# Residual rows copied out of the x units onto partitions 64 to 127, and attention probabilities kept in the area of the turned keys

### What is the reference?

```python
def reference(x, attn_norm_w, w_in, ..., w_out, ffn_norm_w, w_gate, w_up, w_down):
    xn = rms_norm(h_res, attn_norm_w[l])
    proj = jnp.einsum('bsd,de->bse', xn, w_in[l])      # q, k, v, gate_b, gate_c, hc
    ...
    q = rope(rms_norm(q, q_norm_w[l]), cos, sin)
    k = rope(rms_norm(k, k_norm_w[l]), cos, sin)
    attn = diff_attention(q, k, v, lam)                # softmax(half 0) - lam * softmax(half 1), chunk mask
    attn = rms_norm(attn, subln_w[l], SUBLN_EPS) * (1.0 - lam_init)
    conv = gate_b * causal_depthwise_conv(gate_c * hc, conv_w[l])
    mixed = jnp.concatenate([attn.reshape(b, s, ATTN_WIDTH), conv], axis=-1)
    h_res = h_res + jnp.einsum('bse,ed->bsd', mixed, w_out[l])
    fn = rms_norm(h_res, ffn_norm_w[l])
    g = jnp.einsum('bsd,df->bsf', fn, w_gate[l])
    u = jnp.einsum('bsd,df->bsf', fn, w_up[l])
    return h_res + jnp.einsum('bsf,fd->bsd', jax.nn.silu(g) * u, w_down[l])
```

### Which lines change?

The own load of the residual rows, its input and its semaphore go. `x_rows` units hold the core's own 64 rows on partitions 0 to 63 of their first tile, so ScalarE copies them from there, 64 x 512 at each of the four X units, into `resid`, which now lies on partitions 64 to 127 of the first half of `cv` (under it, on partitions 0 to 63, are `bottom` and `wide`). `add_resid` adds the upper PSUM half and then the lower one straight to `resid`; the O and D blocks have no `copy_bottom` any more. The second half of `cv` stays a place for weights to the end. The probabilities move to the area `kt`, laid out by pairs of heads, so that the two places of `rot` are free for weights from `DONE["H0.1"]` (the keys are turned), and the two of `kt` only from `DONE["X3"]`; before, `kt` was free from the end of the scores (H1.3) and `rot` from `DONE["X3"]`. The matmuls that read the probabilities read them in four pieces of 128 columns. The diff, with little context and without the signature of `build`:

```diff
--- before.py
+++ after.py
@@ -94,6 +94,10 @@
+COPIED = [b for b in BLOCKS if b[0] not in "OD"]
+COPY_NTH = {b: n for n, b in enumerate(COPIED)}
+
+
 def last_of(b):
@@ -122,13 +126,13 @@
 PLACES += [("qq", n, 0, UNIT_OF["Q1.0"]) for n in range(2)]
-PLACES += [("cv", 0, 0, UNIT_OF["Q1.0"]), ("cv", 1, 0, UNIT_OF["O1.0"])]
+PLACES += [("cv", 0, 0, UNIT_OF["Q1.0"]), ("cv", 1, 0, UNITS)]
 PLACES += [("res", 0, DONE["K3"], UNITS)]
 PLACES += [("khi", 0, KT, UNIT_OF["B0.0"]), ("khi", 1, DONE["C0.2"], UNITS)]
-PLACES += [("kt", n, AFTER_SCORES, UNITS) for n in range(2)]
+PLACES += [("rot", n, DONE["H0.1"], UNITS) for n in range(2)]
 PLACES += [("qq", n, AFTER_SCORES, UNIT_OF["G1.0"]) for n in range(2)]
 PLACES += [("khi", 0, DONE["X3"], UNITS)]
-PLACES += [("rot", n, DONE["X3"], UNITS) for n in range(2)]
+PLACES += [("kt", n, DONE["X3"], UNITS) for n in range(2)]
@@ -266,11 +270,12 @@
     rot_a = at("rot_a", rot, [P, 2, ST, NB])
-    a_t = at("a_t", rot, [P, ST, HEADS, OWN])
-    a_lo = at("a_lo", rot, [P, ST, HEADS, OWN], F32R)
-    a_hi = at("a_hi", rot + 8 * K, [P, ST, HEADS, OWN], F32R)
     k_t = at("k_t", kt, [P, HEADS, SEQ])
+
+    a_parts = at("a_parts", kt, [P, HP, 2, ST, 2 * OWN])
+    a_rounded = at("a_rounded", kt, [P, HP, 2, ST, 2 * OWN], F32R)
+    a_t, a_lo, a_hi = a_parts[:, :, 0, :, :], a_rounded[:, :, 0, :, :], a_rounded[:, :, 1, :, :]
@@ -298,7 +303,7 @@
     z = [at(f"z{n}", o, [P, HEADS, OWN]) for n, o in enumerate([own_area + 2 * n * K for n in range(3)] + [mix_area + 2 * K])]
-    resid = at("resid", cv + 8 * K, [OWN, D])
+    resid = at("resid", cv, [P, D])[OWN:P, :]
     staged = at("staged", res, [P, PACK_B])
@@ -351,7 +356,7 @@
     s_first = [sem(f"first_tiles_loaded{n}") for n in range(4)]
-    s_resid = sem("resid_loaded")
+    s_xown = sem("own_x_rows_kept")
     s_last = [sem(f"last_tiles_loaded{n}") for n in range(UK)]
@@ -618,10 +623,10 @@
             def copy_bottom(b):
-                n = NTH[b]
+                n = COPY_NTH[b]
                 act.wait_ge(s_used, DONE[last_of(b)])
                 if n >= 2:
-                    act.wait_ge(s_evac, n - 1)
+                    act.wait_ge(s_evac, NTH[COPIED[n - 2]] + 1)
                 act.activation(bottom[:, n % 2, :], bank[OWN:P, BANK[b], :], ACT.Copy).then_inc(s_bottom, 1)
@@ -646,9 +651,9 @@
             def a_round(half):
-                heads = slice(half * HEADS // 2, (half + 1) * HEADS // 2)
-                act.wait_ge(s_at, heads.stop // 2)
-                act.activation(a_hi[:, :, heads, :], a_t[:, :, heads, :], ACT.Copy).then_inc(s_ahi, 1)
+                pairs = slice(half * HP // 2, (half + 1) * HP // 2)
+                act.wait_ge(s_at, pairs.stop)
+                act.activation(a_hi[:, pairs, :, :], a_t[:, pairs, :, :], ACT.Copy).then_inc(s_ahi, 1)
@@ -708,6 +713,9 @@
                 raw = w_raw[place(f"X{m}")][:, :].rearrange("p (t d) -> p t d", t=ST)[:, :, d]
+                if p % 2 == 0:
+                    act.activation(resid[:, m * NB:(m + 1) * NB], w_raw[place(f"X{m}")][0:OWN, 0:NB],
+                                   ACT.Copy).then_inc(s_xown, 1)
                 act.activation(rows_hi[p % 2][:, :, :], raw, ACT.Copy).then_inc(s_rhi, 1)
@@ -749,10 +757,6 @@
             for b in range(DB):
-                copy_bottom(f"O{b}")
-                if b == 0:
-
-                    act.dma_start(resid[:, :], x_own).then_inc(s_resid, 16)
                 resid_square(b)
@@ -775,13 +779,6 @@
             hid_out(FB - 1)
-            for b in range(DB - 1):
-                copy_bottom(f"D{b}")
-
-            act.wait_ge(s_odd, 1)
-            act.wait_ge(s_evac, NTH[f"D{DB - 2}"])
-            act.activation(bottom[:, NTH[f"D{DB - 1}"] % 2, :], bank[OWN:P, BANK[f"D{DB - 1}"], :],
-                           ACT.Copy).then_inc(s_bottom, 1)
@@ -839,8 +836,8 @@
             def add_bottom(dst, b):
-                dve.wait_ge(s_bottom, NTH[b] + 1)
-                dve.tensor_tensor(dst, bank[0:OWN, BANK[b], :], bottom[:, NTH[b] % 2, :], ALU.add).then_inc(s_evac, 1)
+                dve.wait_ge(s_bottom, COPY_NTH[b] + 1)
+                dve.tensor_tensor(dst, bank[0:OWN, BANK[b], :], bottom[:, COPY_NTH[b] % 2, :], ALU.add).then_inc(s_evac, 1)
@@ -870,14 +867,13 @@
                 dve.wait_ge(s_aturn, p + 1)
-                dst = a_t[:, :, 2 * p:2 * p + 2, :].rearrange("p t h q -> p t (h q)")
-                dve.tensor_tensor(dst, bank[:, COMB_BANK, :].rearrange("p (t c) -> p t c", t=ST),
+                dve.tensor_tensor(a_t[:, p, :, :], bank[:, COMB_BANK, :].rearrange("p (t c) -> p t c", t=ST),
                                   x_rstd[:, :].unsqueeze(2).to_broadcast([P, ST, 2 * OWN]), ALU.mult).then_inc(s_at, 1)
             def a_rest(half):
-                heads = slice(half * HEADS // 2, (half + 1) * HEADS // 2)
+                pairs = slice(half * HP // 2, (half + 1) * HP // 2)
                 dve.wait_ge(s_ahi, half + 1)
-                dve.tensor_tensor(a_lo[:, :, heads, :], a_t[:, :, heads, :], a_hi[:, :, heads, :].bitcast(F32),
+                dve.tensor_tensor(a_lo[:, pairs, :, :], a_t[:, pairs, :, :], a_hi[:, pairs, :, :].bitcast(F32),
                                   ALU.subtract).then_inc(s_alo, 1)
@@ -1029,10 +1025,9 @@
                     dve.wait_ge(s_evac, NTH[b])
-                dve.tensor_tensor(part, bank[0:OWN, BANK[b], :], part, ALU.add).then_inc(s_res, 1)
+                dve.tensor_tensor(part, bank[OWN:P, BANK[b], :], part, ALU.add).then_inc(s_res, 1)
                 dve.wait_ge(s_res, step + 1)
-                dve.wait_ge(s_bottom, NTH[b] + 1)
-                dve.tensor_tensor(part, bottom[:, NTH[b] % 2, :], part, ALU.add).then_inc(s_evac, 1)
+                dve.tensor_tensor(part, bank[0:OWN, BANK[b], :], part, ALU.add).then_inc(s_evac, 1)
@@ -1063,7 +1058,7 @@
-            dve.wait_ge(s_resid, 16)
+            dve.wait_ge(s_xown, DB)
             for b in range(DB):
@@ -1088,9 +1083,9 @@
             part = resid[:, (DB - 1) * NB:DB * NB]
-            dve.wait_ge(s_bottom, NTH[b] + 1)
+            dve.wait_ge(s_odd, 1)
             dve.wait_ge(s_evac, NTH[b])
-            dve.tensor_tensor(part, bottom[:, NTH[b] % 2, :], part, ALU.add).then_inc(s_res, 1)
+            dve.tensor_tensor(part, bank[OWN:P, BANK[b], :], part, ALU.add).then_inc(s_res, 1)
             dve.wait_ge(s_res, 2 * DB)
@@ -1299,7 +1294,7 @@
                 lo_rows = w_lo[n][:, :].rearrange("p (t d) -> p t d", t=ST)
-                dst = bank[:, X_BANKS[k % 2], :]
+                dst = bank[:, X_BANKS[k % 2], :].rearrange("p (a c) -> p a c", a=HP)
                 pe.wait_ge(s_rlo, k // 2 + 1)
@@ -1308,9 +1303,9 @@
                 for t in range(ST):
-                    pe.matmul(dst, hi[:, t, d_hi], a_hi[:, t, :, :], start=t == 0, stop=False)
-                    pe.matmul(dst, hi[:, t, d_hi], a_lo[:, t, :, :], start=False, stop=False)
-                    ins = pe.matmul(dst, lo_rows[:, t, d], a_hi[:, t, :, :], start=False, stop=t == ST - 1)
+                    pe.matmul(dst, hi[:, t, d_hi], a_hi[:, :, t, :], start=t == 0, stop=False)
+                    pe.matmul(dst, hi[:, t, d_hi], a_lo[:, :, t, :], start=False, stop=False)
+                    ins = pe.matmul(dst, lo_rows[:, t, d], a_hi[:, :, t, :], start=False, stop=t == ST - 1)
                 ins.then_inc(s_z if kk < UK - 1 else s_used, 1)
@@ -1360,7 +1355,7 @@
                     ins = pe.transpose(bank[:, O_TURNS[b % 2], k * OWN:(k + 1) * OWN],
-                                       resid[:, b * NB + k * P:b * NB + (k + 1) * P], ident[0:OWN, 0:OWN])
+                                       resid[:, b * NB + k * P:b * NB + (k + 1) * P], ident[OWN:P, OWN:P])
                 ins.then_inc(s_fturn, 1)
@@ -1445,7 +1440,7 @@
                      "x_turned": np.ascontiguousarray(turned), "x_rows": np.ascontiguousarray(by_rows),
-                     "x_own": np.ascontiguousarray(mine[:OWN]), **shared, "pack_a": np.ascontiguousarray(pack_a),
+                     **shared, "pack_a": np.ascontiguousarray(pack_a),
                      "pack_b": np.ascontiguousarray(pack_b), "mask_rows": np.tile(key_mask(order, core)[None, :], (P, 1))})
     nc = bass.Bass("TRN2", target_bir_lowering=False, dynamic_dma_scratch_size=1024)
```

More of the change, by code:

```diff
@@ L230, in halo_keep, with build @@
     return keep
-def build(nc, x_first, k_first, x_turned, x_rows, x_own, w_k, w_v, w_in, w_out, w_gate, w_up, w_down, pack_a, pack_b, mask_rows, out):
+def build(nc, x_first, k_first, x_turned, x_rows, w_k, w_v, w_in, w_out, w_gate, w_up, w_down, pack_a, pack_b, mask_rows, out):
     K = 1024
```

### Where does the old version spend its time?

One profiled execution on the slowest core, in us unless ns is written; L12 is line 12 of the kernel. 1 busy time (PEld: TensorE's weight loads), 2 busy tenths in 40 slices (PEclk: granted clock), 3 DMA queues, 4 the chain that ended last, 5 costly groups with the idle time before them and its releaser, 6 DMA issues.

```text
span 669.7 us, 7335 instructions; the slowest of 8 cores (667.4 to 669.7 us)
## 1 busy us (share of the span) xinstructions
PE 538.4 (80%) x2614; PEld 248.0 (37%) x2614; DVE 158.4 (24%) x269; ACT 123.3 (18%) x196; POOL 21.8 (3%) x31
## 2 busy tenths in 40 slices
PE   5999999999999999449999976686666666766556
PEld 4888873323357767113333321122112212112111
DVE  3645559666422010212111111001001000000000
ACT  4444312433122222212211111001001000000000
POOL 0100002301100000000000000000000000000000
PEclk9999999999899999759999999979989999899999
DMA  8999969999999999999999999999999999999997
GB/s 253 321 324 329 329 221 298 326 336 335 336 337 326 333 336 334 340 318 339 337 338 336 336 336 335 338 340 338 336 332 333 337 337 299 315 337 301 309 341 241
DMA packets 30964, 216.30 MB, mean 323 GB/s; under 512 B 3472, under 2 KB 3600, under 8 KB 5136
## 3 DMA queue, kind: packets, MB, share of 16 engines
q1 hardware_dynamic: 30704, 215.23, 97.0%
q10 hardware_dynamic: 224, 0.59, 0.4%
HBM read 215.29 MB, written 0.52 MB: 322 GB/s over the span
## 4 chain that ended last, share of the span: by engine, by line
PE 50%; DMA 37%; SPq 7%; DVE 2%; issue 1%; ACT 1%; DVEq 0%; ACTq 0%
PE bank L1234 22%; DMA w_raw<-in_w_down 21%; PE bank L1106 13%; DMA w_raw<-in_w_gate 8%; SPq L506 7%; DMA w_raw<-in_w_up 6%; PE bank L1311 2%; PE bank L1260 2%; PE bank L1326 2%; PE bank L1312 2%; PE bank L1313 2%; DMA resid<-in_x_own 2%; DMA w_raw<-in_k_first 1%; PE bank L1148 1%; PE bank L1170 1%
## 5 line engine op out<-in xcount | busy, mean ns | idle before, releaser
L1234 PE MATMUL bank<-w_raw,fn 128*64 128x512 f32 x704 | 166.3, 613 | 47.3 <-DMA w_raw<-in_w_up 24.7
L1234 PE MATMUL bank<-w_raw,hid 128*64 128x512 f32 x344 | 84.9, 611 | 48.3 <-DMA w_raw<-in_w_down 48.2
L1234 PEld LDWEIGHTS bank<-w_raw,fn 128*64 128x64 f32 x704 | 51.9, 139 | 153.0 <-issue 152.6
L625 ACT ACTIVATE bottom<-bank 64x512 f32<-64x512 f32 x37 | 22.0, 594 | 300.6 <-PE bank L1234 288.1
L1234 PEld LDWEIGHTS bank<-w_raw,hid 128*64 128x64 f32 x344 | 24.9, 137 | 107.5 <-issue 107.5
L1234 PE MATMUL bank<-w_raw,own 128*64 128x512 f32 x256 | 62.9, 618 | 0.0
L1106 PE MATMUL bank<-wh,xh 128*128 128x512 f32 x128 | 50.4, 405 | 7.6 <-ACT wh L599 7.6
L1106 PE MATMUL bank<-w_lo,xh 128*128 128x512 f32 x128 | 49.5, 397 | 0.0
L1106 PE MATMUL bank<-wh,w_lo 128*128 128x512 f32 x128 | 48.7, 389 | 0.0
L1032 DVE TENSOR_TENSOR resid<-bank,resid 64x512 f32<-64x512 f32 x7 | 4.8, 683 | 123.9 <-PE bank L1234 107.5
L1234 PE MATMUL bank<-w_raw,mix 128*64 128x512 f32 x128 | 33.1, 665 | 1.1 <-DVE mix L1057 1.1
(11 more groups left out here) (145 smaller groups left out, 392.1 us busy)
## 6 DMA issues: line engine op xcount, KB each, us to landing
w_raw<-in_w_gate SPq DMA_DIRECT2D x44, 1024.0 KB, 23.0
w_raw<-in_w_up SPq DMA_DIRECT2D x44, 1024.0 KB, 27.6
w_raw<-in_w_down SPq DMA_DIRECT2D x43, 1024.0 KB, 12.5
w_raw<-in_w_in SPq DMA_DIRECT2D x32, 1024.0 KB, 21.8
w_raw<-in_w_out SPq DMA_DIRECT2D x16, 1024.0 KB, 20.5
w_raw<-in_w_v SPq DMA_DIRECT2D x8, 1024.0 KB, 19.1
w_raw<-in_w_k SPq DMA_DIRECT2D x7, 1024.0 KB, 26.7
w_raw<-in_x_rows SPq DMA_DIRECT2D x4, 1024.0 KB, 17.0
```

Source lines behind the costliest of these rows:

```text
L625: act.activation(bottom[:, n % 2, :], bank[OWN:P, BANK[b], :], ACT.Copy).then_inc(s_bottom, 1)
L1234: ins = pe.matmul(bank[rows, BANK[b], :], operand[:, skip + k, 0:OWN], w[:, kk * NB:(kk + 1) * NB], start=first and k < 2, stop=last and k ...
```

### How long did it take before?

| | us |
|---|---|
| median of 2 runs | 690.75 (672.05 to 709.45) |
| profiled execution, own time | 671.28 |
| span of its slowest core | 669.7 |
| PE busy | 538.4 (80%) |
| DVE busy | 158.4 (24%) |
| ACT busy | 123.3 (18%) |

### Did it help?

The edit hardly moved the run time (-0.46%).

The changed kernel takes 669.22 us (median of 41 runs) where the kernel before takes 672.36 us (40 runs): ratio 0.9954, 95% interval 0.9941 to 0.9967, so 3.1 us less, 2.3 to 4.0 by the interval. (The 690.75 us given ahead of the prediction is the middle of two runs, one of them disturbed; the ratios leave such runs out.) The forecast was 670 us, 2.0 us less than the 672.0 it started from.

What follows compares the result with a forecast made beforehand. The prediction took the stream of weight bytes as the bound: 672.0 us, minus 1.6 for the residual load's bytes, minus 0.6 for half the slowdown around it, gave about 670 us, range 664 to 676.

Steps and rivals of the forecast that it cites:

- The bytes of the load: Residual-row load removed from the weight stream: 0.52 MB at 338 GB/s, 1.6 us less.
- the weights' stream is the bound: Whole kernel: weight queue busy 97.0% of the span, so engine changes count only through bytes or a dry queue.
- the 10 us by which TensorE comes earlier: At the removed load's 10.30 us wait: TensorE gets those 10 us early, then waits for weights instead.
- the load's price beyond its bytes: Stretch around the load, 303 GB/s against 338: 1.2 us more comes back if the load slowed it; half counted.
- the stream had no hole behind 105 us to fill: Weight queue from 105 us on: no hole for the places that the change frees earlier to fill.
- the moving of the probabilities and of four places: Places freed at other times: no hole to fill from 105 us; the new plan may shift earlier holes a microsecond either way.
- the hole from 90 to 105 us: DMA share 0.57 and 0.35 in two 5 us stretches, before every place freed earlier; may shift a microsecond either way.
- the feared way to the slower side: A place that comes free late dries the queue again, for about 5.4 us: 676 us; slower by over 2%: 0.03.
- ScalarE's four copies and the addends on the other half of the partitions: Copies of about 0.6 us each before the x rows' rounding, and addends on other partitions; TensorE has slack for them.

### Why the forecast held, and what it sized a little too small

The forecast took 2.0 us off the time; 3.1 us went, ratio 0.9954 (0.9941 to 0.9967). The main cause is that the separate 512 KB load of the residual rows is gone from a stream of weights that bounds the kernel: put back late into the changed kernel it took 662.69 us, where on the same chip the kernel with the rows copied out of the x units, and the moved places left out, took 660.09 us, 2.6 us less. The bytes of the load are 0.52 MB, 1.6 us, so late it costs about 1 us beyond them. Loaded eight times, early, it cost 16.3 us, 2.0 us each; a single early load, with the added place closed, 1.3 us (ratio 0.9937 beside 0.9913, each known to 0.002), which can't be told from its bytes. Moving the probabilities and four places alone gave nothing (1.0001). These runs are on two chips other, as far as the times tell, than that of the 3.1 us, where two traces say the same: the eight cores moved 9.33 MB between 281 and 310 us, the load's 0.52 MB among them, and 9.63 MB after, 0.82 MB more of weights, 2.4 us.

Point by point:

- That the weights' stream is the bound, and that the 10 us by which TensorE comes earlier are not won: right. On the mean of the eight cores TensorE was busy 27.7 us instead of 17.6 between 281 and 310 us and 200.5 us instead of 209.6 between 310 and 600 us, so 9.2 of the 10.1 us that it did earlier were less work later, while the DMA share stayed at 1.00. About 7 of the 10 us were no gain. On the chip where the stream ran dry behind that wait (below), the wait did cost time.
- The term that was mis-sized is the load's price beyond its bytes. The forecast saw 303 GB/s around the load against 338, worked out 1.2 us from it, and counted half. That made 2.2 us, rounded to 2.0 in the forecast. The late load measured 2.6 us, so about 1.0 us beyond its bytes, most of the 1.2 us, and the windows of the first two traces say 2.4 us; the loads issued early were cheaper, 2.0 us each of eight. Each of the two ratios behind the 2.6 us is known to 0.0014, so 1 us either way is possible, and no run separates the price of the late load from that of TensorE's wait for it. The packets show that the load is dearer than its bytes: in the kernel with eight loads the DMA engines took 3.9 us per MB of the loads and 3.0 us per MB of the weights. The Trainium skill, "SBUF — State Buffer", section "Door 1: The DMA port swizzle (why `[64,N]` ≈ `[32,N]`)", says that a transfer to 64 partitions reaches only 8 of the 16 ports and measures 196 GB/s against 328 for 128 partitions; the trace agrees in direction, at 1.3 times the price per byte instead of its 1.7, and the trace decides. That the 64 partitions are the reason here is not shown: no run loaded the same bytes to 128 partitions. The load ran on ScalarE's queue, yet with eight loads the weights' share of the engines fell to 78.9% beside it, from 200 to 265 us: by the Trainium skill, "DMA: Bandwidth & Descriptors", section "Issuing engines are not separate DMA queues", all queues end on the same 16 engines, and the trace agrees.
- That the stream had no hole behind 105 us to fill: true, at the load, of the trace that it rested on, where the DMA share over the eight cores was 0.99 from 293 to 305 us (a small dip to 0.95 from 600 to 620 us stands in both kernels), and not true in general. On another chip the same kernel ran dry behind TensorE's wait: a share of 0.51 in 7 us on one core, 0.34 in 5 us on another, 0.71 from 293 to 305 us over the eight, about 2.9 us lost. There the change is worth 5.5 us (664.55 to 659.04 us, ratio 0.9913). On a third chip the kernel with the moved places alone ran dry in the same way (0.75). What goes with the hole is how long the weights issued from 281 to 293 us were in flight: 18.0 to 22.5 us in the first trace, 13.1 to 15.9 us and 13.8 to 18.2 us in the two that ran dry, while TensorE waited some 10 us for the load. With the load put back and the added place open it was 15.9 to 21.3 us and the stream stayed nearly full (0.99 from 293 to 305 us); with the place closed, 12.7 to 18.0 us, and 0.78. Either of two things that the change does closes the hole by itself: the added place (with load and wait back, 0.9953 with the place and 1.0013 without, on two chips), or the missing wait (without the place, 0.9937 with the load early and 1.0013 with it late, on one).
- That the moving of the probabilities and of four places is worth nothing: right. Alone it gave 1.0001 (0.9992 to 1.001).
- That the hole from 90 to 105 us would stay: right, DMA share 0.60 before and 0.59 after over the eight cores. It was the feared way to the slower side, and it did not come about.
- That ScalarE's four copies and the addends on the other half of the partitions are in the slack: right. TensorE was busy 75.00 of 75 us from 190 to 265 us in both kernels, and the first addition of a block took 694 ns at its median instead of 683. With the load put back, the added place closed and the rest of the change left in, the new additions and dropped copies among it, the ratio to the kernel before was 1.0013 (0.9998 to 1.0027).

What stays open: why the first ratio is 0.9954 and not lower was read from one trace of each kernel, in which the hole is absent. The kernel before moved 333 GB/s per core between 190 and 265 us there and 339 GB/s on the chip where it ran dry; that a faster stream leaves less in flight, and so decides on the hole, is an inference, and neither the speed nor the chip was varied alone. The 2.4 us of the windows are a mean over the cores and are no share of the 3.1 us, which is the slowest core's: in the two traces the mean core gained 6.0 us and the slowest 3.7 us. The stream of the second trace is also 0.7 to 1.2% faster from 105 to 265 us, ahead of any residual load, and the moved places alone gained nothing; so part of those 6.0 us is a difference between two executions. Why the cores of the changed kernel end 8.2 us apart and those of the kernel before 2.3 us has no shown cause.

### What carries over to other kernels?

In a kernel bound by a stream, a small load beside the stream costs about its bytes or more (here, to half of the partitions, 2.0 us early and 2.6 us late for 0.52 MB, whose bytes are 1.6 us), so data that passes by in the stream is better copied from there. An engine that is not the bottleneck may still dry the stream up: with some 10 us of waiting the stream stayed full with one more 1 MB place in the ring and lost about 3 us without it. Whether a DMA share of 1.00 has any reserve behind it is not seen from the share; look at another chip, or at how long the transfers are in flight (here 13 to 18 us of it ran dry behind that wait, 16 to 22 us hardly or not at all), before counting a wait as free.

### What did the runs show of the hardware?

- The same kernel moved its weights at different speeds in two measurements, the second on another chip as far as the times tell: 333 and 339 GB/s per core between 190 and 265 us, 672.4 and 664.6 us in all. The same change was worth 0.46% in one and 0.87% in the other.
- A 512 KB load to 64 partitions took the 16 DMA engines 3.9 us per MB beside 3.0 us per MB for 1 MB loads to 128 partitions in the same stretch (200 to 265 us of the kernel with eight such loads).
- Beside the late load the windows of 281 to 293 us moved 300 GB/s over the eight cores at a DMA share of 1.00, without it 324 GB/s at the same share: the share shows no loss when packets merely get slower.
